# Compression phases of a sparse-attention layer: one plain fp32 matmul in place of three on rounded high and low parts

## The diff under test

The weights w1 of the compression stay one fp32 copy on the chip, and the turned rows are used as they are. The rounded copies of the rows on ScalarE, the low parts on VectorE, and the low parts of the weights on VectorE and GpSimd are gone with their semaphores; each trio of matmuls becomes one. The slots of the turned rows and their number stay.

```diff
-        x_ = cut(x_room, [("w1_hi", 4096), ("w1_lo", 4096), ("vc", 512), ("kc", 510), ("gap", 2)])
-        w1_hi = sb("w1_hi", [P, 2, 2, 8, HID], F32R, over="x_room")
-        w1_lo = sb("w1_lo", [P, 2, 2, 8, HID], F32R, over="x_room", skip=4096)
+        x_ = cut(x_room, [("w1", 4096), ("gap2", 4096), ("vc", 512), ("kc", 510), ("gap", 2)])
+        w1 = x_["w1"].rearrange("p (v r k f) -> p v r k f", v=2, r=2, k=8)
...
-            pool.wait_ge(w1_high, 2)
-            pool.tensor_tensor(w1_lo[:, 1], w1_raw[1], w1_hi[:, 1].bitcast(F32), ALU.subtract).then_inc(w1_low[1], 1)
...
-            def high_phase(i, u, n):
-
-                act.wait_ge(ch_turned, i + 1)
-                act.activation(ch_hi[:, u, :, 0:n], ch_raw[:, u, :, 0:n], ACT.Copy).then_inc(ch_high, 1)
...
-                act.activation(w1_hi[:, v], w1_raw[v], ACT.Copy).then_inc(w1_high, 1)
-            for i in range(XP):
-                high_phase(i, i % 4, 32)
+                act.activation(w1[:, v], w1_raw[v], ACT.Copy).then_inc(w1_high, 1)
...
-            def low_phase(i, u, n):
-
-                dve.wait_ge(ch_high, i + 1)
-                dve.tensor_tensor(ch_lo[:, u, :, 0:n], ch_raw[:, u, :, 0:n], ch_hi[:, u, :, 0:n].bitcast(F32), ALU.subtract)\
-                    .then_inc(ch_low, 1)
...
-            dve.wait_ge(w1_high, 1)
-            dve.tensor_tensor(w1_lo[:, 0], w1_raw[0], w1_hi[:, 0].bitcast(F32), ALU.subtract).then_inc(w1_low[0], 1)
...
-                    hi, lo = [x[:, pl, :, 0:n].rearrange("p (g h) c -> p g h c", h=2)[:, :, dh] for x in (ch_hi, ch_lo)]
+                    src = ch_raw[:, pl, :, 0:n].rearrange("p (g h) c -> p g h c", h=2)[:, :, dh]
                     for r in range(2):
-                        out = bank(2 + v)[:, r * 256:r * 256 + KV * n]
-                        pe.matmul(out, w1_hi[:, v, r, 2 * pl + dh, :], hi, start=pl + dh + r == 0, stop=False)
-                        pe.matmul(out, w1_hi[:, v, r, 2 * pl + dh, :], lo, start=False, stop=False)
-                        last = pe.matmul(out, w1_lo[:, v, r, 2 * pl + dh, :], hi, start=False, stop=pl + dh + r == 5)
+                        last = pe.matmul(bank(2 + v)[:, r * 256:r * 256 + KV * n], w1[:, v, r, 2 * pl + dh, :], src,
+                                         start=pl + dh + r == 0, stop=pl + dh + r == 5)
                 last.then_inc(ch_used, 1)
...
-                pe.wait_ge(ch_low, i + 1)
-                if i % 4 == 0:
-                    pe.wait_ge(w1_low[i // 4], 1)
+                pe.wait_ge(ch_turned, i + 1)
+                if i == 0:
+                    pe.wait_ge(w1_high, 2)
...
-                pe.wait_ge(ch_low, b * XS + (o * XS + XP + i + 1))
+                pe.wait_ge(ch_turned, b * XS + (o * XS + XP + i + 1))
```

More of the change, by code:

```diff
@@ L371, in bass_hybrid_trunk_step @@
                           ("vnew", 512)])
-        ch_hi = sb("ch_hi", [P, 4, 8, 64], F32R, over="w_room")
-        ch_lo = sb("ch_lo", [P, 4, 8, 64], F32R, over="w_room", skip=2048)
         ch_raw = w_["ch_lo"].rearrange("p (u k c) -> p u k c", u=4, k=8)
@@ L437, in bass_hybrid_trunk_step @@
         ch_turned = sem("ch_turned")
-        ch_high = sem("ch_high")
-        ch_low = sem("ch_low")
         ch_used = sem("ch_used")
@@ L779, in _ @@
             pool.wait_ge(w1_high, 2)
-            pool.wait_ge(w1_low[0], 1)
-            pool.wait_ge(w1_low[1], 1)
             chunk_loads(0, 0)
@@ L1077, in weights @@
                 ins.then_inc(w_exp, 1)
-            def high_chunk(b, o, i):
-                high_phase(b * XS + (o * XS + XP + i), i % 4, 64)
             def first_half_of(b, o, k):
@@ L1089, in along @@
             def along(b, o, i, following=True):
[L1092 to L1097, removed]
+                if i + 3 < XS and i % 4 == 0 and i >= 4:
+                    first_half_of(b, o, i // 4 - 1)
             def gelu_of(b, o, v):
@@ L1160, in attend @@
                         copy_unit(b, o, a + 1)
-            for i in range(3):
-                high_chunk(0, 0, i)
             for i in range(XS):
@@ L1407, in _ @@
                     prompt_turn(i)
-                low_phase(i, i % 4, 32)
             for v in range(2):
@@ L1543, in turn @@
                               chunk_pairs[G % 2][:, :, c0:c0 + 256].rearrange("p t (k c) -> p t k c", c=32)).then_inc(ch_turned, 1)
-            def low(b, o, i):
-                low_phase(b * XS + (o * XS + XP + i), i % 4, 64)
             def second_half_of(b, o, k):
@@ L1562, in along @@
                     second_half_of(b, o, (i + 3) // 4 - 2)
[L1563 to L1566, removed]
             def query_set(b, o):
@@ L1731, in _ @@
                 turn(0, 0, i)
-            for i in range(2):
-                low(0, 0, i)
             for i in range(XS):
```

## The program it belongs to

```python
def compress_blocks(x, pe, w1, b1, w2):
    ...
    hid = b1
    for r in range(rc):
        hid = hid + jnp.einsum('bcpgd,pdf->bcgf', xc[:, r:r + nb] + pe[r][:, None, :], w1[r])
    return jax.nn.gelu(hid) @ w2
```

## Baseline

| what | value |
|---|---|
| time, median of 3 runs (lowest, highest) | 3141.97 us (3138.89, 3143.57) |
| the profiled execution: time, span | 3144.69 us, 3142.9 us |
| TensorE matmul busy, records | 2990.6 us (95%), 21525 |
| TensorE weight load busy | 2582.5 us (82%) |
| VectorE busy | 1165.4 us (37%) |
| ScalarE busy | 914.1 us (29%) |
| GpSimd busy | 927.5 us (30%) |
| share of the chain that ended last: TensorE, VectorE, DMA | 85%, 7%, 3% |

### Its profile

The page is one execution under the profiler, slowest core; times in us unless marked ns, Lnnn a source line. Parts: engine busy times, 40 slices in busy tenths (PEclk is TensorE's granted clock), DMA queues, the critical chain, the costliest instruction groups (busy, mean ns, idle before and its releaser), DMA issues.

```text
span 3142.9 us, 49613 instructions
## 1 busy us (share of the span) xinstructions
PE 2990.6 (95%) x21525; PEld 2582.5 (82%) x21525; DVE 1165.4 (37%) x2684; ACT 914.1 (29%) x1488; POOL 927.5 (30%) x486
## 2 busy tenths in 40 slices
PE   8999999999999999999995799999999997999998
PEld 8989977599898898997985458888788873798996
DVE  1111145411111411114101667777777762411123
ACT  2111121121111211111201555555555652221120
POOL 3333431133333333342412442112111111233331
PEclk9999999999999999999995899999999999999999
DMA  5223222232333222323343003555555562232231
GB/s 153 79 79 88 88 84 98 54 81 78 91 88 85 77 82 78 87 90 62 100 119 121 19 1 121 190 213 193 198 202 205 212 200 96 67 85 84 81 96 52
DMA packets 282897, 336.00 MB, mean 107 GB/s; under 512 B 47061, under 2 KB 233685, under 8 KB 264880
## 3 DMA queue, kind: packets, MB, share of 16 engines
q1 hardware_dynamic: 260008, 188.15, 20.9%
q0 software_dynamic: 21216, 139.89, 12.6%
q10 hardware_dynamic: 1456, 4.78, 0.4%
HBM read 326.57 MB, written 14.58 MB: 109 GB/s over the span
## 4 chain that ended last, share of the span: by engine, by line
PE 85%; DVE 7%; DMA 3%; ACT 2%; issue 1%; POOL 1%; DVEq 0%; ACTq 0%; PEldq 0%
PE psum L1762 35%; PE psum L1884 5%; PE psum L1885 5%; PE psum L1886 5%; PE psum L1943 4%; PE psum L2111 3%; PE psum L2080 3%; PE psum L2113 3%; PE psum L2112 3%; PE psum L2303 2%; DMA big<-in_cache_l_slc_kv,idx 2%; PE psum L1826 2%; PE psum L1822 2%; PE psum L2195 1%; PE psum L2283 1%
## 5 line engine op out<-in xcount | busy, mean ns | idle before, releaser
L683 POOL TENSOR_TENSOR w_lo<-ring,w_hi 128x2048 fp32r<-128x2048 f32 (+3 forms) x161 | 675.1, 4196 | 1271.0 <-ACT w_hi L857 1271.0
L1762 PE MATMUL psum<-x_hi,w_hi 128*128 128x288 f32 (+1 forms) x2704 | 580.5, 296 | 8.4 <-DVE h_both L1264 5.7
L1762 PE MATMUL psum<-x_hi,w_lo 128*128 128x288 f32 (+1 forms) x2704 | 579.8, 296 | 0.0
L1762 PE MATMUL psum<-x_lo,w_hi 128*128 128x288 f32 (+1 forms) x2704 | 579.4, 296 | 0.0
L1762 PEld LDWEIGHTS psum<-x_hi,w_hi 128*128 128x128 f32 (+1 forms) x2704 | 435.6, 189 | 11.1 <-issue 8.6
L1762 PEld LDWEIGHTS psum<-x_hi,w_lo 128*128 128x128 f32 (+1 forms) x2704 | 435.8, 189 | 0.2
L1762 PEld LDWEIGHTS psum<-x_lo,w_hi 128*128 128x128 f32 (+1 forms) x2704 | 435.6, 188 | 0.2
L857 ACT ACTIVATE w_hi<-ring 128x2048 fp32r<-128x2048 f32 (+3 forms) x161 | 281.6, 1755 | 453.7 <-DMA ring<-in_w_ffn_in 216.7
L1259 DVE TENSOR_TENSOR h_both<-act_tmp,psum 128x576 fp32r<-128x576 f32 x88 | 66.4, 754 | 877.0 <-ACT act_tmp L885 877.0
L2111 PE MATMUL psum<-ch_hi,w_hi 128*128 128x256 f32 (+1 forms) x1056 | 322.5, 305 | 15.5 <-DVE ch_lo L1383 15.5
L2113 PE MATMUL psum<-ch_hi,w_lo 128*128 128x256 f32 (+1 forms) x1056 | 304.1, 288 | 0.0
(11 more groups left out here) (276 smaller groups left out, 4018.2 us busy)
## 6 DMA issues: line engine op xcount, KB each, us to landing
ring<-in_w_ffn_in SPq DMA_DIRECT2D x168, 512.0 KB
ring<-in_w_ffn_out SPq DMA_DIRECT2D x32, 1024.0 KB
extras<-in_cache_l_win_kv SPq DMA_DIRECT2D x8, 1024.0 KB, 6.7
out<-in_cache_l_win_kv SPq DMA_DIRECT2D x1, 8064.0 KB
ring<-in_w_ffn_out SPq DMA_DIRECT2D x8, 768.0 KB
ring<-in_w_in_even SPq DMA_DIRECT2D x6, 1024.0 KB
ring<-in_w_in_odd SPq DMA_DIRECT2D x6, 1024.0 KB
ring<-in_w_ffn_out SPq DMA_DIRECT2D x8, 512.0 KB
```

The source lines that it names most:

```text
L683: ins = pool.tensor_tensor(w_lo[0:r, s, c0:c1], ring[0:r, s, c0:c1], w_hi[0:r, s, c0:c1].bitcast(F32), ALU.subtract)
L1762: last = pe.matmul(out[:, c], lhsT, rhs[:, c * TH:(c + 1) * TH], start=start, stop=stop)
```

## Timing with the edit

Slower: a run takes 0.68% more time than it did.

The changed kernel takes 3164.03 us (median of 4 runs, 3162.87 to 3167.07) against 3142.19 us: a ratio of 1.0068, 95% interval 1.0056 to 1.008. It is slower by 22 us.

What follows compares the result with a forecast made beforehand. The prediction took TensorE to bound the kernel where the change acts. Its terms, 102 - 17 - 10 = 75 us more, gave 3217 us, between 3178 and 3258 us, with a chance of 0.88 for slower by over 0.2%.

Steps and rivals of the forecast that it cites:

- TensorE bounds the loop and the copies and subtractions are mostly hidden: Sample loop: TensorE busy 191.0 and 186.0 of 200 us, waits for low parts 6.1 us, so removed helper work mostly hidden.
- plain matmuls run as two records of 430 to 445 ns together: Compression matmuls: each plain one of 256 columns runs as two records, about 430 to 445 ns, read from the output projections.
- a trio costs 320 to 350 ns: Compression matmuls: three rounded ones cost about 320 ns at 106 ns each, up to 350 if weight loads show through.
- the sum over 1024 of them: All 1024 trios made plain: 80 to 128 us more TensorE time, say 102.
- 17 us of idle time would come back in the loop: Sample loop: slower phases fill part of TensorE's idleness of 9 (later 14) of 200 us, perhaps 17 us back.
- the prompt's part gives 10 us: Prompt's compression: the splits of the weights and low parts leave the path, perhaps 10 us saved.
- the trios might run at the rate of three weight loads: Strongest rival: trios at 450 ns cost more than two plain records; kernel near 3105 us; faster by over 0.2%: chance 0.09.
- All three terms of the prediction: Whole kernel: 102 us more for matmuls, 17 us back from loop idleness, 10 us back in the prompt's compression.

## Review

### Why the prediction was right in direction and wrong in size

The main cause, as measured: the kernel is slower because one plain fp32 matmul of 256 columns runs as two records of 217 ns, 434 ns, and replaces a trio of rounded records at steps of 120 ns, 360 ns. With no rounding copies or subtractions in either kernel, three rounded matmuls in place of each plain one (on one rounded tile in place of the turned rows) gave 3110.37 us, and the plain one 3164.03 us: the kind of matmul costs 54 us by the medians. By the traces it is 59.7 us: 75 us for the samples' matmuls, less 12 us for the prompt's, less 6 us of idle time that the longer phases fill, plus 3 us elsewhere. Taking the helpers away (copies, subtractions and splits) returned 33 us of it (3143.3 us with them, 3110.37 us without, both with trios); what remains is the 22 us by which the changed kernel is slower.

In what follows, the loop is the stretch in which the phases of samples 2 to 8 are woven into the attention of the sample before: 896 trios, 611.3 us before and 643.1 us in the changed kernel.

- That TensorE bounds the loop and the copies and subtractions are mostly hidden: half right. With plain matmuls they are hidden entirely: putting them back left the loop at 643.3 us against 643.1. With trios they were not: without them the loop fell from 611.3 to 583.5 us. TensorE's waits that name VectorE's subtraction came to 2.7 us in the loop, and the prediction took them, with 3.4 us outside of it, for the whole price; the rest stood under other names. These are TensorE's waits in the loop, of the kernel before:

```profile
PE psum L2283 <- DMA big<-in_cache_l_slc_kv,idx: 10.3, 6, 3.1
PE psum L2342 <- ACT w_room L994: 7.1, 9, 1.1
...
PE psum L2303 <- ACT big L1111: 3.9, 5, 0.9
PE psum L2111 <- DVE ch_lo L1383: 2.7, 6, 0.4
```

  and of trios without copies and subtractions, where only this one and one of 4.8 us that both kernels have are left:

```profile
PE psum L2241 <- DMA big<-in_cache_l_slc_kv,idx: 7.6, 6, 1.7
```

  The attention's own copies on ScalarE (7.1 and 3.9 us) had stood in line behind the rounding copies. In one such place, in the timeline of the kernel before, ScalarE idles 2.33 us until VectorE has turned the rows for the rounding copy; the attention's copy (L994) follows at 2069.27 us, and TensorE has idled 0.82 us for it:

```profile
2068.73 0.63 ACT L967 ACTIVATE ch_hi<-w_room 128x512 fp32r<-128x512 f32 x1 [2.33 <-DVE w_room L1542]
...
2069.57 0.69 PE L2342 MATMUL psum<-w_room 8*128 8x256 f32 x2 [0.82 <-ACT w_room L994]
```

  With plain matmuls, copies kept or not, all but some 6 us of such waits are gone.

- That plain matmuls run as two records of 430 to 445 ns together: right, 434 ns.

- That a trio costs 320 to 350 ns: wrong, and the largest single error. The prediction took the difference of the mean durations for 512 and 256 columns (106 ns) as the price of a record; that leaves out what every record costs beside its columns. The steps in the stream were 120 ns for 256 columns and 227 ns for 512 (18 steps between these two lines of the timeline of the kernel before):

```profile
2899.86 0.40 PE L1884 MATMUL psum<-w_hi,h_both 128*128 128x512 f32 x1
...
2903.95 0.39 PE L1884 MATMUL psum<-w_hi,h_both 128*128 128x512 f32 x1
```

  That is 107 ns for the 256 further columns, so at these two widths 13 ns come on top in each record. A plain record of 256 columns took 217 ns, 3 ns over twice 107. The price per matmul was therefore 74 ns, not 100, and the sum over 1024 of them 75 us, not 102. The means of records could not show this; the starts of neighbouring records in the trace of the kernel before would have.

- That 17 us of idle time would come back in the loop, as slower phases fill it: the mechanism was right, the size was not. With plain matmuls TensorE idled 6.3 us in the loop even with the copies and subtractions kept, where it had idled 29.3 us. 22.9 us came back as idle time in the changed kernel (6.4 us left). About 11 us more came back as busy time: the same trios and attention kept TensorE busy for 582.05 us with the helpers and 571.06 us without. Part of that is the clock. The granted clock was 0.99 on average in the loop before, 1.00 with trios without helpers, and 1.00 in the changed kernel; around four spots in the loop before it was 0.74 to 0.79, and each spot holds idle time of TensorE (busy time by stretch, kernel before):

```profile
2066.00:2074.00 8.00, 7.18 (x46) 6.74 (x45) 7.29 (x25) 3.14 (x9) 0.00 (x0) 0.79 0.31 131
2293.00:2300.00 7.00, 4.84 (x26) 4.47 (x28) 0.51 (x1) 2.01 (x4) 0.00 (x0) 0.76 0.28 111
2333.00:2341.00 8.00, 7.18 (x46) 6.76 (x45) 6.72 (x25) 3.51 (x8) 0.00 (x0) 0.79 0.18 74
2508.00:2514.00 6.00, 5.12 (x29) 4.70 (x28) 5.60 (x19) 2.41 (x6) 0.00 (x0) 0.74 0.16 66
```

  What the clock took there is, by these rows, some 0.21 x 8 + 0.24 x 7 + 0.21 x 8 + 0.26 x 6 = 6.6 us. How the other 4 us of busy time come about stays open, as the ends of records are modelled.

- That the prompt's part gives 10 us: too little, it gave 19.2 us by the first sample's phases (5.9 + 12.0 + 1.3). The prediction counted only the splits that leave the path, and put the change of the prompt's own matmuls at nothing. The splits and low parts are the 5.9 us: with plain matmuls and the helpers kept, the phases started at 1696.1 us, as before (1696.3). The 12 us are the matmuls' own, at the clock that each kind was granted there: 96 rounded records of 128 columns took 21.2 us with the helpers and 21.3 us without, 64 plain records 9.5 us with them and 9.2 us without. In the prompt, at 128 columns, the plain matmul is the cheaper one. Not all of it would stay without the rest of the change: the prompt's phases made plain by themselves gave 9 us (3133.87 against 3143.3 us), as GpSimd's half of the weight split then held up the attention behind them (TensorE waited 11.1 us for GpSimd at one point).

- That the trios might run at the rate of three weight loads, 150 ns each, so that the kernel ends faster: not so; the steps of the records, each with its weight load, were 120 ns, and the kernel is slower.

The sum, corrected: 75 us for the matmuls of the samples (65.7 in the loop, 9.3 in the first sample's phases: 55.5 against 46.2 us with trios and no helpers), minus 34 us in the loop (22.9 idle, 11.0 busy), minus 0.9 us in the first sample's phases (47.1 against 46.2), minus 19.2 us around the prompt, plus 1.4 us behind the loop: 22 us. All three terms of the prediction erred to the same side, by 27, 18 and 9 us; together that is more than the 39 us from the forecast of 3217 us down to the end of its range.

### What to carry to other kernels

Price a matmul by the step from one start to the next in a dense stream, at the width that is used; means and differences of means miss what each record adds to its columns, and with three records in place of two that is where the answer lies. When one change both lengthens the bound engine's work and shortens the helpers', make the two halves apart: here the helpers' half was worth 33 us with the old matmuls and 10 us with the new ones (3173.78 us with the helpers kept, 3164.03 us without; 6.6 us between the two traces, 5.7 of them the later start of the prompt's phases). A wait is put down to the last releaser, so the cost of a helper that crowds its engine appears under the name of that engine's other work.

### What was not expected of the hardware

At 128 columns three rounded matmuls were not three quarters of a plain one. At a granted clock of 0.50 (1.2 GHz) the prompt's rounded records of 128 columns started every 213 ns. Rounded records of 256 columns took no longer at that clock: in one of the four spots of the loop before, 10 steps lie between these two lines of its timeline, 213 ns each (granted clock 0.50 from 2296.50 to 2298.70 us):

```profile
2296.54 0.41 PE L2112 MATMUL psum<-ch_lo,w_hi 128*128 128x256 f32 x1
...
2298.67 0.41 PE L2113 MATMUL psum<-ch_hi,w_lo 128*128 128x256 f32 x1
```

Plain records of 128 columns started at the same 0.50 every 217 ns (12 in 2.6 us). So three of the one cost 640 ns against 433 ns for two of the other, and halving the columns of a rounded record saved nothing of its time. Whether its weight load or something else sets this floor, no run here shows.

The clock went with it. In the kernel before TensorE stood nearly idle ahead of the prompt's phases (busy 1.88 of 11.30 us, clock 0.50), then worked through 96 rounded records for 21.2 us, busy 20.71 us, and the granted clock stayed at 0.50; so it did with the same records and no helpers. With plain records behind a like idle time it rose early. Busy time by stretch of the changed kernel:

```profile
1690.40:1693.00 2.60, 2.60 (x12) 2.60 (x13) 0.45 (x1) 0.00 (x0) 2.38 (x4) 0.50 0.68 4
1693.00:1694.00 1.00, 1.00 (x7) 1.00 (x6) 0.00 (x0) 0.00 (x0) 0.00 (x0) 0.50 0.48 4
1694.00:1696.00 2.00, 2.00 (x19) 2.00 (x19) 0.90 (x3) 0.01 (x1) 0.00 (x0) 0.98 0.12 1
1696.00:1699.60 3.60, 3.53 (x32) 3.33 (x30) 0.72 (x2) 0.30 (x2) 0.00 (x0) 1.00 0.00 0
```

All three kernels with plain prompt phases show it (mean clock in them 0.80, 0.77 and 0.78), both with rounded ones do not (0.50). Rounded records of 256 columns kept the full clock where they had it (1.00 through the 46.2 us of the first sample's phases with trios and no helpers); whether they raise it, no stretch shows, since in the four spots of the loop other matmuls stood among them before it rose. Why a TensorE that is busy throughout kept the lower clock through the prompt's rounded records, no run here shows. The earlier rise is worth about 5 of the 12 us: at 217 ns throughout, 64 plain records would have taken 13.9 us; they took 9.2, the rounded ones 21.2.
